# Layer-norm sums by trees of additions, and a third memory key of layer 1 in the second turn of layer 0's expert stage

### What is the reference?

```python
def layer_norm(x, g, b):
    mu = jnp.mean(xf, axis=-1, keepdims=True)
    var = jnp.mean(jnp.square(xf - mu), axis=-1, keepdims=True)
    return (xf - mu) * lax.rsqrt(var + NORM_EPS) * g + b

def conformer_conv(h, ...):            # layer 0's mixer
    a, gate = jnp.split(h @ w_in + b_in, 2, axis=-1)
    u = depthwise_causal_conv(a * jax.nn.sigmoid(gate), w_dw) + b_dw     # 31 taps
    return jax.nn.silu(layer_norm(u, ln_g, ln_b)) @ w_out + b_out

def mem_cross_attention(h, mem_n, wq, wkv, wo):    # 4 heads of 256
    k, v = jnp.split(mem_n @ wkv, 2, axis=-1)      # depends on the memory only
    ...

for i in range(2):
    h = h + (conformer_conv if i == 0 else mla)(rms_norm(h))
    h = h + mem_cross_attention(rms_norm(h), rms_norm(mem, norm_mem[i]), ...)
    h = h + hierarchical_moe(rms_norm(h))          # 32 experts, top 2 of 8 in the top group of 4
return rms_norm(h)
```

### Which lines change?

The two sums over chunks, each one reduction over a strided view, become three levels of additions of halves; the second begins on the first half of the squares. ScalarE loads the table of Sqrt before it empties the last value tile. Key head 2 of layer 1 leaves the place behind the variance matmul; its transfer and its matmuls go to the second turn of layer 0's expert stage, between the halves of that turn's second scatter.

```diff
--- before.py
+++ after.py
@@ -216,21 +216,20 @@
     N_MLA_DOWN, N_UQ, N_UKV, N_MO = 3, 3, 2, 4
     U_CIN = 0
 
-    LATE_KEYS = 2
+    LATE_KEYS = 3
     U_XK0 = N_CIN
     U_XV1 = [U_XK0 + N_KV]
-    U_XK1_2 = U_XV1[0] + 2
-    U_COUT = U_XK1_2 + 1
+    U_COUT = U_XV1[0] + 2
     U_XQ0 = U_COUT + N_COUT
     U_XO0 = U_XQ0 + N_XQ
     U_XK1_3 = U_XO0 + N_XO
     U_MOE0 = U_XK1_3 + 1
     HOMES, UP_HOMES = (5, 8), QUAD
 
-    LATE = ([("key", 0)], [("key", 1)], [("value", 0), ("value", 1)])
-    LATE_UNITS = (1, 1, 2)
+    LATE = ([("key", 0)], [("key", 1), ("key", 2)], [("value", 0), ("value", 1)])
+    LATE_UNITS = (1, 2, 2)
     U_LATE = [U_MOE0 + len(FIRST_UNITS) - HOMES[0] + 3 * EG * (k + 1) + sum(LATE_UNITS[:k]) for k in range(3)]
-    U_XK = [[U_XK0 + j for j in range(4)], [U_LATE[0], U_LATE[1], U_XK1_2, U_XK1_3]]
+    U_XK = [[U_XK0 + j for j in range(4)], [U_LATE[0], U_LATE[1], U_LATE[1] + 1, U_XK1_3]]
     U_XV1.append(U_LATE[2])
     U_XV = [[U_XK0 + 4, U_XK0 + 6], U_XV1]
     U_DOWN = U_MOE0 + 3 * E - HOMES[0] + sum(LATE_UNITS)
@@ -264,7 +263,6 @@
     tiles.add("mu", "dve")
     tiles.add("xv1_0_1", "act")
     tiles.add("var", "act")
-    tiles.add("xk1_2", "act")
 
     def add_out(name):
         for t in range(TT):
@@ -564,7 +562,7 @@
                 last_tile[U_XK[l][j]] = (late_filled, j + 1) if l == 1 and j < LATE_KEYS else f"xk{l}_{j}"
             for f in range(NH):
                 for q in range(2):
-                    last_tile[U_XV[l][f] + q] = (late_filled, 4) if l == f == 1 else f"xv{l}_{f}_{TT - 1}"
+                    last_tile[U_XV[l][f] + q] = (late_filled, LATE_KEYS + TT) if l == f == 1 else f"xv{l}_{f}_{TT - 1}"
             last_of(U_XQ[l], f"xq{l}", True)
             last_of(U_XO[l], f"xw{l}", False)
         last_of(U_COUT, "cout", False)
@@ -679,7 +677,6 @@
             for f in range(NH):
                 values(0, f)
             values(1, 0)
-            by_channel(U_XK[1][2], A["xa_wkv"][1], 256 * 2)
             for f in range(NH):
                 k_by_p(U_COUT + 2 * f, A["conv_w_out"][0], f)
 
@@ -724,7 +721,7 @@
                     ring_units += [(x, k) for x in TURN_UNITS[QUAD + (second_ups if k == 0 else 0):-len(FIRST_UNITS)]]
                     ring_units += [(x, k + 1) for x in FIRST_UNITS]
                     if s.late:
-                        ring_units += [(x, 0) for x in LATE[k][:1]]
+                        ring_units += [(x, 0) for x in LATE[k] if x != ("value", 1)]
                     if k == TURNS - 2:
                         ring_units += [(x, k + 1) for x in EPILOGUE_UNITS]
                     elif k == s.written - 1:
@@ -968,6 +965,7 @@
                     wait_evac(act, "mu")
                 nc.scalar.activation(conv_sq[:, 4 * q:4 * q + 4, :], conv[:, 4 * q:4 * q + 4, :],
                                      ACT.Square).then_inc(squared, 1)
+            load_table(ACT.Sqrt)
             values(1, 0, 1)
             b = wait_filled(act, "var")
             evac(nc.scalar.activation(ln_rstd, b[:, 0:T], ACT.Sqrt, bias=stat[:, 63:64]), "var")
@@ -975,7 +973,6 @@
                 act.wait_ge(ln_scaled, j // 4 + 1)
                 nc.scalar.activation(hT[:, j, :], conv[:, j, :], ACT.Silu, bias=conv_of[:, j, R_LNB:R_LNB + 1],
                                      scale=conv_of[:, j, R_LNG:R_LNG + 1]).then_inc(swished, 1)
-            keys(1, 2)
 
             def cross(l):
                 i = 2 if l == 0 else 5
@@ -1305,7 +1302,10 @@
 
 
             dve.wait_ge(conv_ready, KD)
-            v.tensor_reduce(out=ln_sum, in_=conv.rearrange("p k t -> p t k"), axis=AX.X, op=ALU.add).then_inc(summed, 1)
+            half, quarter = KD // 2, KD // 4
+            step(v.tensor_tensor(conv_sq[:, 0:half, :], conv[:, 0:half, :], conv[:, half:KD, :], ALU.add))
+            step(v.tensor_tensor(conv_sq[:, 0:quarter, :], conv_sq[:, 0:quarter, :], conv_sq[:, quarter:half, :], ALU.add))
+            v.tensor_tensor(ln_sum, conv_sq[:, 0, :], conv_sq[:, 1, :], ALU.add).then_inc(summed, 1)
             b = wait_filled(dve, "mu")
             for q in range(2):
                 s = conv[:, 4 * q:4 * q + 4, :]
@@ -1313,8 +1313,13 @@
                 if q == 0:
                     ins.then_inc(centred, 1)
             evac(ins, "mu")
-            dve.wait_ge(squared, 2)
-            v.tensor_reduce(out=ln_sum, in_=conv_sq.rearrange("p k t -> p t k"), axis=AX.X, op=ALU.add).then_inc(summed, 1)
+            for q in range(2):
+                dve.wait_ge(squared, q + 1)
+                c = half * q
+                step(v.tensor_tensor(conv_sq[:, c:c + quarter, :], conv_sq[:, c:c + quarter, :],
+                                     conv_sq[:, c + quarter:c + half, :], ALU.add))
+            step(v.tensor_tensor(conv_sq[:, 0:quarter, :], conv_sq[:, 0:quarter, :], conv_sq[:, half:half + quarter, :], ALU.add))
+            v.tensor_tensor(ln_sum, conv_sq[:, 0, :], conv_sq[:, 1, :], ALU.add).then_inc(summed, 1)
             wait_evac(dve, "var")
             step(v.reciprocal(ln_rstd, ln_rstd))
             for q in range(2):
@@ -1922,7 +1926,10 @@
 
                 def late_key(j):
                     b = banks[LATE_BANK]
-                    ready_at(pe, pl, [], ["yd1_1"])
+                    if ("key", j) == LATE[pl.turn][0]:
+                        ready_at(pe, pl, [], ["yd1_1"])
+                    else:
+                        pe.wait_ge(late_kept, j)
                     wait_unit(pe, U_XK[1][j])
                     w = unit(U_XK[1][j], KD, 256)
                     for q in range(2):
```

### What does the profiler show before the change?

One profiled execution on the slowest core, in us unless ns is written; L12 is line 12 of the kernel. 1 busy time (PEld: TensorE's weight loads), 2 busy tenths in 40 slices (PEclk: granted clock), 3 DMA queues, 4 the chain that ended last, 5 costly groups with the idle time before them and its releaser, 6 DMA issues.

```text
span 931.6 us, 12718 instructions
## 1 busy us (share of the span) xinstructions
PE 831.5 (89%) x5224; PEld 522.2 (56%) x5224; DVE 325.4 (35%) x800; ACT 185.1 (20%) x451; POOL 36.9 (4%) x69
## 2 busy tenths in 40 slices
PE   7999999999999887876989999999999996686767
PEld 7888545686575544533545466458747562353332
DVE  3999994112242112111122247211214330122014
ACT  4201013312221001000013336331212210101013
POOL 3200000000000000000000006300000000000000
PEclk9999999999999899889999999999998997988888
DMA  9797344534559999999996950454433999999993
GB/s 310 216 355 248 115 156 136 180 136 191 195 202 422 411 420 421 411 421 413 421 397 217 370 187 1 158 222 141 168 108 148 400 382 421 421 421 422 422 421 149
DMA packets 75418, 264.45 MB, mean 284 GB/s; under 512 B 9134, under 2 KB 34736, under 8 KB 50780
## 3 DMA queue, kind: packets, MB, share of 16 engines
q1 hardware_dynamic: 75134, 262.91, 73.2%
q10 hardware_dynamic: 222, 0.68, 0.3%
HBM read 262.53 MB, written 1.05 MB: 283 GB/s over the span
## 4 chain that ended last, share of the span: by engine, by line
PE 67%; DMA 25%; DVE 3%; ACT 2%; issue 1%; POOL 1%; SPq 1%; POOLq 0%; ACTq 0%; DVEq 0%
PE bank L1737 15%; DMA ring<-in_moe_w_down_dram 12%; DMA ring<-in_moe_w_up_dram 12%; PE bank L1725 10%; PE bank L1965 7%; PE bank L1774 6%; PE bank L2001 5%; PE bank L1942 3%; PE bank L2016 2%; PE bank L2135 2%; PE bank L1930 1%; PE bank L2110 1%; PE bank L1919 1%; PE bank L2157 1%; PE bank L1844 1%
## 5 line engine op out<-in xcount | busy, mean ns | idle before, releaser
L1965 PE MATMUL bank<-ring,scratch 128*32 128x256 f32 x1840 | 132.3, 419 | 39.8 <-DMA ring<-in_moe_w_up_dram 30.6
L1965 PEld LDWEIGHTS bank<-ring,scratch 128*32 128x32 f32 x1840 | 68.2, 120 | 100.3 <-DMA ring<-in_moe_w_up_dram 41.0
L1737 PE MATMUL bank<-ring,hT 128*128 128x512 f32 x256 | 110.6, 592 | 0.0
L2001 PE MATMUL bank<-ring,scratch 128*32 128x512 f32 x512 | 69.3, 690 | 38.1 <-DMA ring<-in_moe_w_down_dram 28.2
L1297 DVE SCALAR_TENSOR_TENSOR scratch<-scratch,prmT 128x256 f32<-128x256 f32 x232 | 97.2, 493 | 0.0
L1737 PEld LDWEIGHTS bank<-ring,hT 128*128 128x128 f32 x256 | 48.6, 190 | 59.6 <-issue 58.8
L881 ACT ACTIVATE scratch<-bank 128x512 f32<-128x512 f32 (+3 forms) x82 | 42.8, 524 | 179.3 <-PE bank L2001 96.9
L1508 DVE TENSOR_TENSOR scratch<-scratch,bank 128x256 f32<-128x256 f32 x16 | 6.7, 421 | 176.8 <-ACT scratch L1045 143.3
L1523 DVE TENSOR_TENSOR h<-h,bank 128x512 f32<-128x512 f32 x64 | 44.0, 687 | 61.2 <-PE bank L2016 60.7
L1942 PEld LDWEIGHTS bank<-scratch,xhat 128*128 128x128 f32 x512 | 58.9, 192 | 7.6 <-issue 6.2
L2001 PEld LDWEIGHTS bank<-ring,scratch 128*32 128x32 f32 x512 | 19.9, 124 | 75.6 <-issue 72.7
(11 more groups left out here) (224 smaller groups left out, 892.6 us busy)
## 6 DMA issues: line engine op xcount, KB each, us to landing
ring<-in_moe_w_gate_dram SPq DMA_DIRECT2D x64, 1024.0 KB, 13.6
ring<-in_moe_w_down_dram SPq DMA_DIRECT2D x64, 1024.0 KB, 16.4
ring<-in_moe_w_up_dram SPq DMA_DIRECT2D x51, 1024.0 KB, 18.6
ring<-in_xa_wkv_dram SPq DMA_DIRECT2D x16, 1024.0 KB, 13.6
ring<-in_conv_w_in_dram SPq DMA_DIRECT2D x8, 1024.0 KB, 10.3
ring<-in_xa_wq_dram SPq DMA_DIRECT2D x8, 1024.0 KB, 7.6
ring<-in_xa_wo_dram SPq DMA_DIRECT2D x8, 1024.0 KB, 6.3
kv<-in_moe_w_up_dram SPq DMA_DIRECT2D x6, 1024.0 KB, 6.7
```

The source lines that it names most:

```text
L1737: ins = mm(b[:, :], lhsT=src[:, k, t * P:(t + 1) * P], rhs=unit(u0 + k // 4, 4, HALF)[:, k % 4, :], start=(k == 0), stop=(k == KD - 1))
L1965: ins = mm(b[e * SLOTS:(e + 1) * SLOTS, half * FF:(half + 1) * FF], lhsT=xg[:, k, q * QUAD + e, :], rhs=w[e][:, k, :], start=(half == k == ...
L2001: ins = mm(bs[f][e * SLOTS:(e + 1) * SLOTS, :], lhsT=hmidT[:, c, e * SLOTS:(e + 1) * SLOTS], rhs=w[e][:, c, f * HALF:(f + 1) * HALF], star ...
```

### What were the times without the change?

| | before |
|---|---|
| median of 3 runs | 933.45 us (932.9 to 935.47) |
| the profiled execution, its time | 933.37 us |
| the profiled execution, its span | 931.6 us |
| mean granted TensorE clock | 0.954 |
| TensorE matmuls, busy | 831.5 us (89%) |
| VectorE busy | 325.4 us (35%) |
| ScalarE busy | 185.1 us (20%) |
| read from HBM | 262.53 MB, 283 GB/s over the span |
| chain that ended last | PE 67%, DMA 25%, DVE 3%, ACT 2% |
| GB/s in slices 13 to 22 of 40 (279 to 512 us) | 422 411 420 421 411 421 413 421 397 217 |

### What was expected?

TensorE was taken to set the pace around the layer norm, weight transfers in layer 0's expert stage. 933.45 - 1.5 (front) + 3.0 (stage) = 935.0, or 933.7 with the clock kept up; forecast 934.6 us, range 931.3 to 937.4.

### Did it help?

About level: a run takes 0.26% more time than it did.

| | before | after |
|---|---|---|
| median of 20 runs | 933.93 us (930.76 to 935.78) | 935.8 us (932.58 to 939.64) |
| ratio to before | | 1.0026, interval 1.0016 to 1.0036 |
| the profiled execution, its time | 933.37 us | 939.14 us |
| the profiled execution, its span | 931.6 us | 937.4 us |
| mean granted clock | 0.954 | 0.955 |

The change costs 2.4 us (0.0026 of 933.93; 1.5 to 3.4 by the interval). That goes by all 20 runs of each, whose means lie 2.35 us apart; the medians lie 1.87 us apart. The two profiled executions lie 5.8 us apart, more than twice that: the one of after is among its kernel's slowest. So the profiles are read here stretch by stretch, and stretches that repeat in several executions are kept apart from those that do not.

What follows compares the result with a forecast made beforehand.

Steps and rivals of the forecast that it cites:

- no measurable change: Whole kernel: time stays about the same, forecast at 934.6 us; chance of same 0.66.
- The sum behind the forecast: Whole kernel: 933.45 - 1.5 for the front + 3.0 for the expert stage = 935.0 us.
- the trees of additions are hidden behind the value tile but for 0.45 us: Layer norm: squares' sum ready at about 139 us, but TensorE busy until 140.8; only 0.45 us of waiting goes.
- without the key the output projection starts at 145.6 us instead of 148.7: Front: without the key's 6.9 us of matmuls as cover, the projection starts at 145.6 after 4.1 us of idleness.
- all this gains 2.7 us at full clock: Front: earlier projection start, its first tile paced by 4.04 us of Silus, gains 2.7 us at full clock.
- the idleness then takes back 1.2 us by a lower clock and leaves 1.5: Front: the idle stretch before the output projection has a price, leaving about 1.5 of the 2.7 us gain.
- The two rows that it was drawn from: Earlier profile: 32 matmuls took 5.34 us after 4.23 us of waiting, 3.64 us after 1.31 us.
- the key costs 3.0 us in the stage: Layer 0's expert stage: 1 MB more at 417 GB/s, 2.5 us, plus about 0.5 us for a lower rate.
- the key's matmuls fall where TensorE waits for weights: Layer 0's expert stage: the key's 6.9 us of matmuls fall in TensorE's waits for weights anyway.
- The strongest way to slower: Second turn: late key holds gate and up slots 7 us longer, ring dry some 3 us, 938 us; slower 0.20.
- To faster: Expert stage: the transfers absorb the key, time 931 us; chance of faster 0.14.

### Why the forecast of hardly any change held, and which term was mis-sized

The forecast was 934.6 us, in a range of 931.3 to 937.4; measured were 935.8, against 933.93 before, a ratio of 1.0026 (1.0016 to 1.0036). The time lies inside the range. It is not "no measurable change", as the interval leaves out 1: over 20 runs each the change costs 1.5 to 3.4 us. The sum behind the forecast, 935.0, had the sign of that, 1.6 us of loss where 2.4 were measured.

The main cause: one more 1 MB unit in the second turn of layer 0's expert stage, whose transfers run without a pause, makes that stage 3.06 us longer. From the first gather to the start of the last down matmuls it took 220.70 us in the mean of two kernels that do not load the third key there (220.63 and 220.77), and 223.76 in the mean of five that do (223.58 to 224.13). With the unit's transfer cut to one eighth the stage took 221.86 us, and with its matmuls cut to one eighth 223.58: the transfer costs, the matmuls do not.

The front, from the mu matmul to the end of the output projection, gives little of it back. It took 42.80 us before, and 42.18 after. Two further kernels have the front of after unchanged, those with the key's transfer or its matmuls cut in the expert stage, and they took 42.89 and 42.77 us (chains of waits, the output projection in each):

```profile
...
145.75 30.71 PE bank L1746 x64
...
```

```profile
...
144.78 30.58 PE bank L1742 x64
...
```

So the front gains 0.62 us in one profile and nothing in two, 0.2 us in the mean, and the stage less the front makes 2.4 to 3.2 us, in the upper part of the measured 1.5 to 3.4.

Point by point:

- That the trees of additions are hidden behind the value tile but for 0.45 us: held. With the trees and the early table load alone the variance matmul came without a wait, and the front was 0.69 us shorter. The two reductions of 3.67 us each became 2.41 us (130.26 to 132.67) and, behind the second square, 1.88 us (137.94 to 139.82) where 1.6 was estimated. The Trainium skill, "VectorE: DVE Perf Modes", section "Rules for kernel authors", calls the reduction the slowest operation of VectorE and advises to consider restructuring it. The trace agrees that it is dear, 3.67 us for 2,048 elements against 1.23 us for an addition that makes 1,024, and shows that it bought little here.
- That without the key the output projection starts at 145.6 us instead of 148.7, after 4.1 us of idleness: held, at 146.10 with a mu matmul that was 0.42 us later; 4.45 us idle.
- That all this gains 2.7 us at full clock, the Silus setting the pace of the projection's first tile: held. With 6 matmuls on constants in the gap, at a granted clock of 1.00, the front took 39.89 us, 2.9 less than before, and the projection 27.71 us instead of 27.47, so the Silus cost it 0.24 us.
- That the idleness then takes back 1.2 us by a lower clock and leaves 1.5: the direction held, the size failed. The two rows that it was drawn from, 5.34 and 3.64 us for the same 32 matmuls, lie 1.70 us apart already. Behind 4.45 us of idleness the projection lost 2.53 us, 27.47 to 30.00; 2.3 of them are the clock, as it takes 27.71 us with the gap filled, and the granted clock was 0.50 from 146 to 150 us. In the two further kernels with the same gap it lost 3.11 and 3.24 us. So 0.6 us remained in one profile and none in two, not 1.5. This is the term of the sum that was mis-sized, by 0.9 us or more.
- That the key costs 3.0 us in the stage, 2.5 by its bytes and 0.5 by a lower rate: the sum held, 3.06. The rate over the turn, 415 GB/s against 417, is worth some 0.3 us, an estimate; no run takes the two parts from each other.
- That the key's matmuls fall where TensorE waits for weights: held. It stood still for 6.20 us in front of the second turn's down matmuls before, and for 1.98 us after.
- The strongest way to slower, that the ring runs dry for 3 us: did not come; the DMA share was 1.01 from 396 to 420 us. With the key's transfer cut to one eighth the share fell to 0.85 for 4 us. To faster, that the transfers absorb the key: excluded by the 3.06 us.

That 935.8 comes so close to 934.6 is in part luck. The kernel before measured 933.93 us over 20 runs where the forecast started from 933.45, and with the front's gain at 0.2 us instead of 1.5 the pieces would give some 936.8, 1 us more than was measured.

What stays open: the pieces of one profile do not always add up to the measured times. With the gap filled by 6 matmuls the front was 2.9 us shorter than before and the stage 3.1 us longer, yet the time was 1.0 to 3.8 us above before (1.0026, 1.0011 to 1.0041). With the key's matmuls cut to one eighth front and stage lose 2.9 us together, and the time rose by 2.7 us at most (1.0013, 0.9998 to 1.0029). Stretches that the change does not touch took 0 to 3.3 us more in some profiles than in others, at a lower granted clock, and nothing here shows what brings that on.

### What carries over to other kernels?

Work that moves from a stretch set by TensorE into one set by transfers is free only in its matmuls: its bytes are paid in full there, here 3.06 us for 1 MB. What stands between two dependent steps may be the cover of a wait; take it out and count the idle time and the slower clock behind it, here 4.45 us of idleness and 2.3 us or more of clock out of the 6.9 us of matmuls that were taken out. Before shortening a VectorE step look at what its consumer is doing at the time: here two reductions of 3.67 us had TensorE wait for only 0.45 us.

### What did the runs show of the hardware?

A stretch of 4.45 to 5.12 us without matmuls was followed each time by a granted clock of 0.50 from 146 to 150 us, but the cost was not one number: 2.5, 2.7, 3.1 and 3.2 us for the same 64 matmuls in four kernels, and no larger behind the longer idleness.

The clock also fell where TensorE was not idle for long, between the router and the first gather: the same work took 12.36 us at a granted clock of 1.00, 14.06 us at 0.88 and 15.70 us at 0.76 in different executions. One pair of profiles would have charged 1.7 us of that to the change.
